# Gate and up projections of a four-FFN encoder step in seven block products a pair

## The chip, the cores and the metric

The kernel runs on one core of one Trainium2 chip. The metric is device time in microseconds, the median of several runs. Beside the timed runs there is one profiled execution, whose trace is read here. Engines: PE (TensorE, matmuls into PSUM), DVE (VectorE), ACT (ScalarE), POOL (GpSimd) and SP, which here only issues DMA transfers. Each engine works through its own list of instructions in order; a wait on a semaphore holds up everything behind it on that engine.

## What is computed

One step of a two-layer streaming encoder on 640 tokens (512 of a new stream, 8 x 16 of running streams), in float32:

```python
def swiglu(x, w_gate, w_up, w_down):
    return (jax.nn.silu(x @ w_gate) * (x @ w_up)) @ w_down

for layer in range(2):
    x = x + 0.5 * swiglu(rms_norm(x, ffn_norm1), ...)   # FFN 0 and 2
    x = x + mixer(rms_norm(x, mix_norm))                # latent attention, then window attention
    x = x + 0.5 * swiglu(rms_norm(x, ffn_norm2), ...)   # FFN 1 and 3
    # after layer 0: shared K/V for layer 1's attention
y = rms_norm(x, final_norm)
```

The model width is 1024 (8 tiles of 128), the FFN width 2816 (22 feature tiles of 128). The four FFNs are the bulk of the work. The change touches their gate and up products.

## The kernel before

Everything is kept transposed: features on the 128 partitions, 640 tokens along the free axis, in two halves of 320. Matmuls run on float32 values split in two parts: `hi` is the value rounded to the matmul's input format, `lo` is the rest. `mm3` (L354) makes each product of a weight tile and an activation tile from three matmuls, hi x lo, lo x hi and hi x hi, into one PSUM sum.

**Weights.** They come in units of one feature tile: 24 blocks of 128 x 128 in three pieces of 8 blocks (512 KB): gate, up and down. SP loads a piece into one of four raw slots (`load_piece`, L308). ACT copies it to its `hi` place (`split_hi`, L321), POOL subtracts to make `lo` (`split_lo`, L338), and SP may load the piece four places later once that subtraction is done (semaphore `w_lo`). Gate and up pieces go to `wa` (two places), down pieces to `wb` (four).

**Gate and up** (`pe_gate_up`, L543). For each feature tile and each half of the tokens PE makes gate and up, 8 x 3 matmuls each, into two of the four banks of `psa`. DVE multiplies both by the token's norm factor `rstd` (`dve_scaled`, L660, L667 and L668 are its two lines), ACT takes Silu of gate (L606), DVE multiplies (L674), ACT copies the high part of the product (L608), DVE subtracts for the low part (L676).

**Down** (`pe_down`, L566). Features are taken in pairs. For a pair PE makes 16 outputs (8 model tiles x 2 halves, `ORDER`), each 2 x 3 matmuls, in the four banks of `psb` in turn: output q waits until DVE has added output q - 4 to the residual stream (`x_upd`). `dve_out` (L684) is that update (L687).

**Order.** In `pe_ffn` (L584) the gate and up products of pair p come ahead of the down products of pair p - 1, so that the elementwise chain of a pair lies beside the next work of PE. The first pair of each FFN is written out ahead of the loop, since the norm ends beside it. DVE's list in `dve_ffn` (L690) has the four scaled, multiplied and split half tiles of pair p, then the 16 updates of pair p - 1. Each engine's list is written out by hand; nothing is scheduled by a planner. Semaphore counts are worked out with `at(it, step, value)`: a value that grows by `step` in each turn of the loop.

Of the kernel before, what the change touches and what calls it, by code (L numbers as in the profile page):

```python
# [77 lines left out]
FIRST_PIECE = [sum(len(x) for x in PIECES[:u]) for u in range(len(UNITS) + 1)]  # L78
UNIT_OF = {name: [u for u, (n, _) in enumerate(UNITS) if n == name] for name, _ in UNITS}
# [37 lines left out]
GU = 2 * FT  # L117
# [41 lines left out]
def program(nc, a, ctx):  # L159
    sb = lambda name, cols, dt=F32: ctx.enter_context(nc.sbuf_tensor(name, [P, cols], dt))  # L160
    sem = lambda name: ctx.enter_context(nc.semaphore(name))

# [15 lines left out]
    acts = sb("acts", 2 * 4 * T, F32R)  # L178
    x = xs[:, :].rearrange("p (d t) -> p d t", t=T)
# [6 lines left out]
    ut = work[:, 4480:5120].rearrange("p (s t) -> p s t", t=HT)  # L186
    eps, eps_q = consts[:, EPS_COL:EPS_COL + 1], consts[:, EPS_COL + 1:EPS_COL + 2]
# [60 lines left out]
        "n_hi", "n_lo", "n_sq", "n_own", "n_sum", "n_std", "n_rstd", "n_gain"))  # L248
    warmed, warm_zero, warm_copy = sem("warmed"), sem("warm_zero"), sem("warm_copy")
# [43 lines left out]
    def used(u, j):  # L293

        name = UNITS[u][0]
        k = u - UNIT_OF[name][0]
        if name.startswith("ffn"):
            if j < 2:
                return gu_mm, GU * int(name[3]) + 2 * (k + 1)
            return out_mm, OUT_BASE[name] + N_OUT * (k // 2 + 1)  # L300
        if name == "wo":
            return out_mm, OUT_BASE[name] + OUT_USED[k]
        if name == "swao":
            return out_mm, OUT_BASE[name] + DT + (6, 3, 8)[k]
# [16 lines left out]
    def split_hi(act, u, j, it=None):  # L321

        p = FIRST_PIECE[u] + j
        act.wait_ge(landed[p % RAW_SLOTS], at(it, 48, 16 * (p // RAW_SLOTS + 1)))
        if SLOT_BEFORE[u, j]:
            s, v = used(*SLOT_BEFORE[u, j])
            if it is not None:

                name = UNITS[u][0] if UNITS[u][0].startswith("ffn") else UNITS[u - 1][0]
                k = u - UNIT_OF[name][0]  # L330
                s, v = (gu_mm, GU * int(name[3]) + 2 * (k - 1)) if j < 2 else (
                    out_mm, OUT_BASE[name] + N_OUT * ((k - 4) // 2 + 1))
            act.wait_ge(s, at(it, 8 if j < 2 else 32, v))
# [4 lines left out]
    def split_lo(pool, u, j, it=None):  # L338
        p = FIRST_PIECE[u] + j
        pool.wait_ge(w_hi, at(it, 12, p + 1))  # L340
        n = PIECES[u][j] * P
        hi, lo = slots(u, j)
        nc.gpsimd.tensor_tensor(lo[:, 0:n], raw[:, (p % RAW_SLOTS) * PIECE:(p % RAW_SLOTS) * PIECE + n],  # L343
                                hi[:, 0:n].bitcast(F32), ALU.subtract).then_inc(w_lo, 1)

# [8 lines left out]
    def mm3(ps, w, xx, first, last):  # L354

        nc.tensor.matmul(ps, w[0], xx[1], start=first, stop=False)  # L356
        nc.tensor.matmul(ps, w[1], xx[0], start=False, stop=False)  # L357
        return nc.tensor.matmul(ps, w[0], xx[0], start=False, stop=last)  # L358
# [69 lines left out]
    def act_start(act):  # L428
# [136 lines left out]

    def pe_down(pe, i, it, cc):  # L566
        u0 = UNIT_OF[f"ffn{i}"][0]
        base = OUT_BASE[f"ffn{i}"]
        pe.wait_ge(w_lo, at(it, 12, FIRST_PIECE[u0] + 6 * cc + 6))
        for q in range(N_OUT):  # L570
            d, h = ORDER[q]
            pe.wait_ge(x_upd, at(it, 32, base + 16 * cc + q - 3))
            if d == 0:
                pe.wait_ge(act_split, at(it, 8, GU * i + 4 * cc + 3 + h))
# [5 lines left out]
            if i == 3 and it is None and q == 11:  # L580
                pe.wait_ge(up_out, 4 * GU)
                pe_norm_sum(pe, N_FINAL, 0)

    def pe_ffn(pe, i, bank_free):  # L584
# [6 lines left out]
        with pe.Fori(0, FFN_LOOPS) as it:  # L591
            for cc in range(2):
                for off in (2 + 2 * cc, 3 + 2 * cc):
                    for h in range(2):
                        pe_gate_up(pe, i, it, off, h)
                pe_down(pe, i, it, cc)
        pe_down(pe, i, None, FT // 2 - 1)

    def act_gate_up(act, i, it, off):

        if i or off >= 2:
            act.wait_ge(out_mm, at(it, 32, OUT_BASE[f"ffn{i}"] + N_OUT * max(off // 2 - 1, 0)))
        for h in range(2):
            n = at(it, 8, GU * i + 2 * off + h + 1)
# [4 lines left out]

    def act_ffn(act, i):  # L610
        u0 = UNIT_OF[f"ffn{i}"][0]

        def tile_step(it, off):
            follows = u0 + off + 1 < len(UNITS)
            if i == 0 and it is None and off < 2:
                pass
            elif it is None and off == 0 and i != 2:
                act_std(act, N_FFN[i], 1)
            elif follows:
                split_hi(act, u0 + off + 1, 0, it)  # L620
                split_hi(act, u0 + off + 1, 1, it)
            early = it is None and off == 0 and i != 2
            if early and i:
                split_hi(act, u0 + 1, 2)
            act_gate_up(act, i, it, off)
            if follows and not early:
                split_hi(act, u0 + off + 1, 2, it)
        for off in range(2):
            tile_step(None, off)
        with act.Fori(0, FFN_LOOPS - 1) as it:  # L630
            for off in range(2, 6):
                tile_step(it, off)
        for off in range(FT - 4, FT):
            tile_step(None, off)

    def pool_ffn(pool, i):
        u0 = UNIT_OF[f"ffn{i}"][0]
        for off in range(2):
            for j in range(2 if i == 0 and off == 0 else 0, 3):
                split_lo(pool, u0 + off + 1, j)  # L640
        with pool.Fori(0, FFN_LOOPS - 1) as it:
            for off in range(2, 6):
                split_lo_unit(pool, u0 + off + 1, it)
        for off in range(FT - 4, FT):
            if u0 + off + 1 < len(UNITS):
                split_lo_unit(pool, u0 + off + 1)
# [7 lines left out]
    def sp_loop(sp, i):  # L654
        u0 = UNIT_OF[f"ffn{i}"][0]
        with sp.Fori(0, FFN_LOOPS) as it:
            for off in range(2, 6):
                load_unit(sp, u0 + off, it)

    def dve_scaled(dve, i, it, off, h):  # L660

        n = GU * i + 2 * off + h
        dve.wait_ge(gu_mm, at(it, 8, n + 1))
        if n >= 2:
            dve.wait_ge(act_split, at(it, 8, n - 1))
        banks = psb[:, 2 * h:2 * h + 2, 0:HT] if i == 0 and it is None and off == 1 else psa[:, 2 * h:2 * h + 2, 0:HT]
# [3 lines left out]
    def dve_product(dve, i, it, off, h):  # L670
        n = GU * i + 2 * off + h
        dve.wait_ge(up_out, at(it, 8, n + 1))
        dve.wait_ge(silu_done, at(it, 8, n + 1))
        nc.vector.tensor_tensor(ut[:, h, :], gt[:, h, :], ut[:, h, :], ALU.mult).then_inc(prod_done, 1)  # L674
        dve.wait_ge(act_hid, at(it, 8, n + 1))
        nc.vector.tensor_tensor(act_lo[:, off % 4, half(h)], ut[:, h, :],  # L676
                                act_hi[:, off % 4, half(h)].bitcast(F32), ALU.subtract).then_inc(act_split, 1)

    def dve_gate_up(dve, i, it, off):
        for h in range(2):  # L680
            dve_scaled(dve, i, it, off, h)
            dve_product(dve, i, it, off, h)
# [7 lines left out]
    def dve_ffn(dve, i, after):  # L690

        base = OUT_BASE[f"ffn{i}"]
        if i != 2:
# [3 lines left out]
            dve_scaled(dve, i, None, 0, 0)  # L697
# [29 lines left out]
    def pe_weights(pe, u):  # L727
        pe.wait_ge(w_lo, FIRST_PIECE[u] + len(PIECES[u]))
# [516 lines left out]
    def dve_prompt(dve):  # L1245
# [79 lines left out]
    def pe_kv(pe):  # L1325
        for g in range(8):
# [3 lines left out]
            bank = pe_bank(pe, "kv", g, [(up_out, 2 * GU)])  # L1330
# [514 lines left out]

    def sp_start(sp):
# [174 lines left out]
    def _(sp):  # L2021
# [14 lines left out]
        sp_sampled_bias(sp)  # L2036
# [228 lines left out]
```

## Time and profile before

| | us |
|---|---|
| median of 3 runs | 2534.16 |
| lowest, highest | 2527.32, 2539.27 |
| the profiled execution | 2525.54 |
| its span, first to last instruction | 2523.7 |
| PE busy | 2455.3 (97%) |
| DVE, POOL, ACT busy | 1155.6, 881.4, 767.8 |
| mean granted clock of PE | 0.995 |

Busy time counts any instruction under way on an engine. Matmuls overlap: one takes 0.31 us in the rows, but they start closer together than that, so the number of matmuls in a stretch tells more than the mean of one.

### The profile page before, as it was taken

To read this page: it belongs to the slowest core of one execution; us is meant where nothing else is said; L and a number is where in the kernel's file an instruction comes from. 1 tells how busy PE (TensorE), PEld (TensorE's weight loads), DVE (VectorE), ACT (ScalarE), POOL (GpSimd) and SP (SyncE) were. 2 spreads that over 40 slices of the span, in tenths; PEclk is the share of its full clock that TensorE was granted. 3 is DMA by queue.
4 is the path that set the end of the run, shared out by engine and by line. 5 is a ranking of instruction groups with operands and counts; after the bars stand their busy time and mean duration, and the time that the engine had idled before them with its cause. 6 is when DMAs were issued, how large, how long until landed. Compare 5 with 4: busy or idle time off the path is not lost.

```text
span 2523.7 us, 42391 instructions
## 1 busy us (share of the span) xinstructions
PE 2455.3 (97%) x16448; PEld 2340.2 (93%) x16448; DVE 1155.6 (46%) x2378; ACT 767.8 (30%) x1505; POOL 881.4 (35%) x592
## 2 busy tenths in 40 slices
PE   8999999998999999999999999999999999999997
PEld 8999999987666999999999999999986899999997
DVE  6434343665355453434346434343455464343435
ACT  6121222423255332121215222222246432222223
POOL 2333333443123334242424433333245243333332
PEclk9999999999999999999999999999999999999998
DMA  5222223234242122222222321212123122222211
GB/s 171 76 75 75 75 75 91 94 137 158 80 149 82 59 76 83 67 79 70 77 73 76 93 91 58 91 58 90 52 105 104 40 93 76 75 75 75 75 50 42
DMA packets 72607, 210.80 MB, mean 84 GB/s; under 512 B 7681, under 2 KB 22049, under 8 KB 71745
## 3 DMA queue, kind: packets, MB, share of 16 engines
q1 hardware_dynamic: 72512, 209.55, 26.3%
q8 instruction: 58, 0.95, 0.2%
q14 instruction: 37, 0.30, 0.0%
HBM read 191.22 MB, written 18.30 MB: 83 GB/s over the span
## 4 chain that ended last, share of the span: by engine, by line
PE 88%; DVE 4%; issue 2%; ACT 2%; POOL 1%; SPq 1%; DMA 1%; DVEq 0%; ACTq 0%; POOLq 0%
PE psa L356 17%; PE psa L357 17%; PE psa L358 17%; PE psb L356 10%; PE psb L357 10%; PE psb L358 10%; DVE split L479 1%; PE psb L1032 1%; PE psa L1168 1%; PE psa L1001 1%; PE psb L1187 1%; DVE work L404 1%; PE psb L1175 1%; PE psa L1002 1%; POOL wa L343 1%
## 5 line engine op out<-in xcount | busy, mean ns | idle before, releaser
L356 PE MATMUL psa<-split,wa 128*128 128x320 f32 (+1 forms) x3040 | 944.5, 311 | 24.4 <-DVE split L479 16.8
L358 PE MATMUL psa<-split,wa 128*128 128x320 f32 x3024 | 935.8, 309 | 0.0
L357 PE MATMUL psa<-split,wa 128*128 128x320 f32 x3024 | 935.7, 309 | 0.0
L343 POOL TENSOR_TENSOR wb<-raw,wb 128x1024 fp32r<-128x1024 f32 (+1 forms) x99 | 235.4, 2378 | 1205.6 <-ACT wb L335 1178.4
L356 PEld LDWEIGHTS psa<-split,wa 128*128 128x128 f32 x3040 | 573.9, 189 | 28.5 <-DVE wa L461 9.6
L357 PEld LDWEIGHTS psa<-split,wa 128*128 128x128 f32 x3024 | 570.8, 189 | 0.9 <-issue 0.2
L358 PEld LDWEIGHTS psa<-split,wa 128*128 128x128 f32 x3024 | 570.5, 189 | 0.0
L343 POOL TENSOR_TENSOR wa<-raw,wa 128x1024 fp32r<-128x1024 f32 x205 | 490.4, 2412 | 169.8 <-ACT wa L335 169.8
L356 PE MATMUL psb<-acts,wb 128*128 128x320 f32 x1440 | 447.4, 311 | 1.9 <-DVE xs L687 1.7
L687 DVE SCALAR_TENSOR_TENSOR xs<-psb,xs 128x320 f32<-128x320 f32 x720 | 341.3, 488 | 229.6 <-PE psb L358 229.6
L357 PE MATMUL psb<-acts,wb 128*128 128x320 f32 x1440 | 444.7, 309 | 0.0
L358 PE MATMUL psb<-acts,wb 128*128 128x320 f32 x1440 | 444.6, 309 | 0.0
L667 DVE TENSOR_TENSOR work<-psa,work 128x320 f32<-128x320 f32 x174 | 85.4, 491 | 703.8 <-PE psa L358 703.7
L606 ACT ACTIVATE work<-work 128x320 f32<-128x320 f32 x176 | 83.0, 471 | 651.7 <-DVE work L667 651.7
L356 PEld LDWEIGHTS psb<-acts,wb 128*128 128x128 f32 x1440 | 270.6, 188 | 6.2 <-DVE xs L687 6.0
L357 PEld LDWEIGHTS psb<-acts,wb 128*128 128x128 f32 x1440 | 270.6, 188 | 0.2
L358 PEld LDWEIGHTS psb<-acts,wb 128*128 128x128 f32 x1440 | 270.6, 188 | 0.0
L335 ACT ACTIVATE wb<-raw 128x1024 fp32r<-128x1024 f32 (+1 forms) x101 | 104.9, 1039 | 467.7 <-PE psb L358 467.7
L335 ACT ACTIVATE wa<-raw 128x1024 fp32r<-128x1024 f32 x211 | 211.8, 1045 | 105.7 <-PE psb L358 43.9
L674 DVE TENSOR_TENSOR work<-work 128x320 f32<-128x320 f32 x176 | 174.2, 990 | 44.6 <-ACT work L606 44.6
L608 ACT ACTIVATE acts<-work 128x320 fp32r<-128x320 f32 x176 | 83.1, 472 | 200.9 <-DVE work L674 200.9
L676 DVE TENSOR_TENSOR acts<-work,acts 128x320 fp32r<-128x320 f32 x176 | 92.9, 528 | 94.6 <-ACT acts L608 94.6
(222 smaller groups left out, 2169.7 us busy)
## 6 DMA issues: line engine op xcount, KB each, us to landing
raw<-in_w SPq DMA_DIRECT2D x310, 512.0 KB, 3.9
park<-xs SPq DMA_DIRECT2D x2, 2560.0 KB, 9.0
work<-in_c_latT SPq DMA_DIRECT2D x8, 512.0 KB, 3.9
work<-in_c_lat SPq DMA_DIRECT2D x8, 512.0 KB, 3.6
xs<-park SPq DMA_DIRECT2D x1, 2560.0 KB, 14.5
xs<-park SPq DMA_DIRECT2D x2, 1280.0 KB, 5.5
y_out<-xs SPq DMA_DIRECT2D x8, 320.0 KB, 3.4
work<-v_park SPq DMA_DIRECT2D x8, 256.0 KB, 3.0
```

Of the source, the lines that this page charges most:

```text
L335: nc.scalar.activation(slots(u, j)[0][:, 0:n], raw[:, (p % RAW_SLOTS) * PIECE:(p % RAW_SLOTS) * PIECE + n], ACT.Copy).then_inc(w_hi, 1)
L343: nc.gpsimd.tensor_tensor(lo[:, 0:n], raw[:, (p % RAW_SLOTS) * PIECE:(p % RAW_SLOTS) * PIECE + n], hi[:, 0:n].bitcast(F32), ALU.subtract). ...
L356: nc.tensor.matmul(ps, w[0], xx[1], start=first, stop=False)
L357: nc.tensor.matmul(ps, w[1], xx[0], start=False, stop=False)
L358: return nc.tensor.matmul(ps, w[0], xx[0], start=False, stop=last)
L404: eng.tensor_tensor(acc[:, half(h)], acc[:, half(h)], sq[:, 3 * h + d % 3, :], ALU.add).then_inc(n_acc[h], 1)
L606: nc.scalar.activation(gt[:, h, :], gt[:, h, :], ACT.Silu).then_inc(silu_done, 1)
L608: nc.scalar.activation(act_hi[:, off % 4, half(h)], ut[:, h, :], ACT.Copy).then_inc(act_hid, 1)
L667: nc.vector.tensor_tensor(gt[:, h, :], banks[:, 0, :], rstd[:, half(h)], ALU.mult).then_inc(gate_out, 1)
L674: nc.vector.tensor_tensor(ut[:, h, :], gt[:, h, :], ut[:, h, :], ALU.mult).then_inc(prod_done, 1)
L676: nc.vector.tensor_tensor(act_lo[:, off % 4, half(h)], ut[:, h, :], act_hi[:, off % 4, half(h)].bitcast(F32), ALU.subtract).then_inc(act_s ...
L687: nc.vector.scalar_tensor_tensor(out=x[:, d, half(h)], in0=psb[:, q % 4, 0:HT], scalar=scale, in1=x[:, d, half(h)], op0=ALU.mult, op1=ALU. ...
```

## The change

Take a pair of feature tiles (two blocks of 128 columns, f = 0, 1), the model width in two halves of 512 (k = 0, 1), and the tokens in two halves (h = 0, 1). Gate and up are then each a product of 2 x 2 blocks, which before takes eight block products. The change makes them in seven, in Winograd's form of Strassen's product, for all pairs but the first of each FFN. The seven products are taken in the order `a11, a12, s1, s2, s3, a22, s4`, each for gate (m = 0) and up (m = 1): 14 products of 4 x 3 matmuls, instead of 192 matmuls now 168. The down products are as before.

- Weights: `s1` to `s4` are sums and differences of weight blocks. DVE makes them in the raw slots themselves (`sum_first`, `sum_second`, `sum_fourth`, 128 x 512 each); `s3` has a place of its own. Each of the 14 operands of a pair is converted by ACT (`operand_hi`) and subtracted by POOL (`operand_lo`), both 128 x 512, in a ring of 7 places. The pieces of a pair are now stored gate, gate, up, up, down, down. A raw slot with gate or up weights is freed only by POOL's operand 12 or 13.
- Activations: `t1, t2, t3, n4` are mixed blocks of the normed activations, made by DVE and ACT beside the first pair (`turn_first`, `turn_second`, `act_base`, `act_turn`).
- Results: products accumulate in PSUM onto sums that ACT has copied out before (`act_snap`, six a pair). DVE adds the snapshots to the banks (`dve_mixed`) and multiplies by `rstd` (`dve_unmixed`). Tiles come in the order `TILE`: (f, h) = (0,0), (1,1), (1,0), (0,1).
- For place, K and V of the shared projection are stored, overwritten, and read back after the third FFN's products; the sampled bias rows are loaded behind that; the bias tables move in `spare`; the unit that follows an FFN is split after its last pair.

The diff, cut to its core:

```diff
+TILE = [(0, 0), (1, 1), (1, 0), (0, 1)]
+RING = 7
     def load_piece(sp, u, j, it=None):
         p = FIRST_PIECE[u] + j
         if p >= RAW_SLOTS:
-            sp.wait_ge(w_lo, at(it, 12, p - RAW_SLOTS + 1))
+            place = ffn_place(p - RAW_SLOTS)
+            if place and place[2] < 4:
+                i, pair, n = place
+                sp.wait_ge(s_lo, at(it, 28, OPERANDS * i + OPS * (pair - 1) + 13 + n // 2))
+            else:
+                sp.wait_ge(w_lo, at(it, 4, N_SINGLE[p - RAW_SLOTS + 1]))
...
+    def operand_hi(act, i, it, pair, j):
+        kind, m, n = KINDS[j // 2], j % 2, OPS * (pair - 1) + j
+        if kind in ("a11", "a12", "a22"):
+            wait_landed(act, i, pair, m, HALVES[kind][0], it)
+        else:
+            second = kind in ("s2", "s4")
+            act.wait_ge(s_sum if second else s_first, ...)
+        if n >= RING:
+            act.wait_ge(gu_mm, at(it, 28, GU * i + 4 + n - RING + 1))
...
+        nc.scalar.activation(ring_hi[:, (j + RING_AT[i]) % RING, :], operand(i, pair, kind, m), ACT.Copy).then_inc(s_hi, 1)
...
+    def pe_products(pe, i, it, pair):
+        for j in range(OPS):
+            kind, m, r = KINDS[j // 2], j % 2, (j + RING_AT[i]) % RING
+            pe.wait_ge(s_lo, at(it, 28, OPERANDS * i + OPS * (pair - 1) + j + 1))
+            if kind == "a11":
+                bank = psa[:, 2 * m, 0:HT]
+                pe.wait_ge(up_out, at(it, 8, PRODS * i + 4 * pair - 1 + m))
...
+            for k in range(QUARTER):
...
+                last = mm3(bank, (ring_hi[:, r, lot(k, P)], ring_lo[:, r, lot(k, P)]), (hi[:, k, :], lo[:, k, :]),
+                           fresh and k == 0, k == QUARTER - 1, not fresh)
+            last.then_inc(gu_mm, 1)
...
+    def act_pair(act, i, it, pair, follows=True):
+        u0 = UNIT_OF[f"ffn{i}"][0] + 2 * pair
+        o = lambda j: operand_hi(act, i, it, pair, j)
+        after = lambda j: follows and operand_hi(act, i, it, pair + 1, j)
...
+        act_prod(act, i, it, pair, 0)
+        o(12)
+        act_snap(act, i, it, pair, 2)
+        o(13)
+        act_snap(act, i, it, pair, 3)
+        act_snap(act, i, it, pair, 4)
+        act_snap(act, i, it, pair, 5)
+        act_silu(act, i, it, pair, 1)
+        split_hi(act, u0, 2, it)
+        act_prod(act, i, it, pair, 1)
+        act_silu(act, i, it, pair, 2)
+        split_hi(act, u0 + 1, 2, it)
+        after(0)
+        after(1)
+        act_prod(act, i, it, pair, 2)
+        act_silu(act, i, it, pair, 3)
+        after(2)
+        after(3)
+        act_prod(act, i, it, pair, 3)
+        after(4)
+        after(5)
...
+    def pool_pair(pool, i, it, pair, follows=True):
+        u0 = UNIT_OF[f"ffn{i}"][0] + 2 * pair
+        for j in range(6, OPS):
+            operand_lo(pool, i, it, pair, j)
+        split_lo(pool, u0, 2, it)
+        split_lo(pool, u0 + 1, 2, it)
+        if follows:
+            for j in range(6):
+                operand_lo(pool, i, it, pair + 1, j)
...
+    def dve_tile(dve, i, it, pair, c):
+        f, h = TILE[c]
+        if c != 2:
+            dve_mixed(dve, i, it, pair, c)
+        dve_unmixed(dve, i, it, pair, c)
+        if c < 3:
+            dve_product(dve, i, it, pair, c, c % 2, (2 * pair + f) % 4, h)
...
-    def dve_ffn(dve, i, after):
+    def dve_ffn(dve, i, after, free):
...
+        turn_first(dve, i)
+        dve_scaled(dve, i, 1, 0)
+        dve_whole(dve, i, 1, 0)
+        turn_second(dve, i)
+        dve_scaled(dve, i, 1, 1)
+        dve_whole(dve, i, 1, 1)
+        for k in range(QUARTER):
+            turn_lo(dve, i, "t2", k)
+        for m in range(2):
+            for kind in ("s3", "s1"):
+                sum_first(dve, i, None, 1, m, kind)
...
+        def pair_step(it, pair, follows):
+            for m in range(2):
+                sum_second(dve, i, it, pair, m)
+            for m in range(2):
+                sum_fourth(dve, i, it, pair, m)
+            for c in range(3):
+                dve_tile(dve, i, it, pair, c)
+            if follows:
+                for kind in ("s3", "s1"):
+                    sum_first(dve, i, it, pair + 1, 0, kind)
+            dve_tile(dve, i, it, pair, 3)
+            for q, (d, h) in enumerate(ORDER):
+                dve_out(dve, base, it, N_OUT * (pair - 1), q, d, h, 0.5)
...
+                if follows and q in (8, 11):
+                    sum_first(dve, i, it, pair + 1, 1, {8: "s3", 11: "s1"}[q])
...
     def sp_window(sp):
         load_unit(sp, U("swaq", 0))
+        sp.wait_ge(gu_mm, 3 * GU)
+        sp.wait_ge(stored, 32)
+        sp.dma_start(kv, a["kv_out"]).then_inc(kv_back, 16)
+        sp_sampled_bias(sp)
         load_unit(sp, U("swaq", 1))
```

## Rows read from the trace of the kernel before

**Rows 1.** The page: the span, and busy time by engine.

```profile
span 2523.7 us, 42391 instructions
PE 2455.3 (97%) x16448; PEld 2340.2 (93%) x16448; DVE 1155.6 (46%) x2378; ACT 767.8 (30%) x1505; POOL 881.4 (35%) x592
```

**Rows 2.** The page: the chain that ended last, shares of the span by engine.

```profile
PE 88%; DVE 4%; issue 2%; ACT 2%; POOL 1%; SPq 1%; DMA 1%; DVEq 0%; ACTq 0%; POOLq 0%
```

**Rows 3.** Stretch, length, busy (count): PE, PEld, DVE, ACT, POOL; PE clock, DMA share, GB/s.

```profile
900.00:1100.00 200.00, 200.00 (x1366) 200.00 (x1365) 81.60 (x147) 47.73 (x70) 72.58 (x31) 1.00 0.27 84
```

**Rows 4.** DVE's instructions in order of time: start, us, operation, [idle before <-releaser].

```profile
951.72 0.49 DVE L667 TENSOR_TENSOR work<-psa,work 128x320 f32<-128x320 f32 x1 [6.55 <-PE psa L358]
952.13 0.48 DVE L668 TENSOR_TENSOR work<-psa,work 128x320 f32<-128x320 f32 x1
952.81 0.49 DVE L674 TENSOR_TENSOR work<-work 128x320 f32<-128x320 f32 x1 [0.21 <-ACT work L606]
...
966.21 0.48 DVE L668 TENSOR_TENSOR work<-psa,work 128x320 f32<-128x320 f32 x1
966.89 2.44 DVE L674 TENSOR_TENSOR work<-work 128x320 f32<-128x320 f32 x1 [0.21 <-ACT work L606]
...
978.12 0.49 DVE L687 SCALAR_TENSOR_TENSOR xs<-psb,xs 128x320 f32<-128x320 f32 x1 [0.39 <-PE psb L358]
...
994.05 0.49 DVE L667 TENSOR_TENSOR work<-psa,work 128x320 f32<-128x320 f32 x1 [6.64 <-PE psa L358]
```

**Rows 5.** What PE waited for in the whole span: us, times, longest.

```profile
PE psb L356 <- DVE xs L687: 1.7, 4, 0.4
```

**Rows 6.** POOL's instructions in the same stretch.

```profile
961.88 2.40 POOL L343 TENSOR_TENSOR wb<-raw,wb 128x1024 fp32r<-128x1024 f32 x1 [8.97 <-ACT wb L335]
964.24 4.75 POOL L343 TENSOR_TENSOR wa<-raw,wa 128x1024 fp32r<-128x1024 f32 x2
```

**Rows 7.** ACT's instructions in the same stretch.

```profile
960.76 1.04 ACT L335 ACTIVATE wb<-raw 128x1024 fp32r<-128x1024 f32 x1
966.32 0.47 ACT L606 ACTIVATE work<-work 128x320 f32<-128x320 f32 x1 [2.62 <-DVE work L667]
```

**Rows 8.** POOL and DVE early in FFN 0, in order of time.

```profile
50.35 5.02 POOL L343 TENSOR_TENSOR wa<-raw,wa 128x1024 fp32r<-128x1024 f32 x2
52.46 0.65 DVE L674 TENSOR_TENSOR work<-work 128x320 f32<-128x320 f32 x1 [0.21 <-ACT work L606]
```

**Rows 9.** What the queue of weight loads waited for: us, times, longest.

```profile
SPq L315 <- POOL wb L343: 1252.4, 86, 21.2
SPq L315 <- POOL wa L343: 470.5, 183, 43.8
```

**Rows 10.** Loads of weight pieces: KB each, us from issue to landing.

```profile
raw<-in_w SPq DMA_DIRECT2D x310, 512.0 KB, 3.9
...
DMA to landing us min/median/max: 2.3/3.9/10.9
```

**Rows 11.** Operations of other widths on DVE, POOL and ACT.

```profile
24.10 1.22 DVE L461 TENSOR_TENSOR wb<-raw,wb 128x1024 fp32r<-128x1024 f32 x1
473.09 0.87 POOL L404 TENSOR_TENSOR work<-work 128x320 f32<-128x320 f32 x1 [0.22 <-ACT work L394]
L1094 ACT ACTIVATE xs<-psb 128x512 f32<-128x512 f32 x16 | 9.5, 596 | 44.1 <-PE psb L1033 43.9 <-PE psb L1019 0.2
```

**Rows 12.** PE: the last matmul of a gate and up group.

```profile
951.37 0.31 PE L358 MATMUL psa<-split,wa 128*128 128x320 f32 x1
```

**Rows 13.** Slices of 2 us ahead of FFN 1 (columns as in rows 3).

```profile
872.00:874.00 2.00, 1.08 (x8) 0.81 (x6) 2.00 (x2) 0.00 (x0) 2.00 (x2) 1.00 0.11 14
874.00:876.00 2.00, 0.31 (x1) 0.31 (x2) 2.00 (x3) 0.00 (x0) 1.28 (x1) 0.80 0.68 248
876.00:878.00 2.00, 2.00 (x8) 1.80 (x8) 2.00 (x6) 0.00 (x0) 0.00 (x0) 0.50 0.66 225
878.00:880.00 2.00, 2.00 (x12) 1.80 (x11) 2.00 (x6) 1.24 (x3) 0.00 (x0) 0.85 0.09 37
```

More of the change, by code:

```diff
@@ L78, with ffn_place, piece @@
 FIRST_PIECE = [sum(len(x) for x in PIECES[:u]) for u in range(len(UNITS) + 1)]
+FFN_AT = {name: FIRST_PIECE[u] for u, (name, _) in reversed(list(enumerate(UNITS))) if name.startswith("ffn")}
+PAIRS = FT // 2
+def ffn_place(p):
+    for name, first in FFN_AT.items():
+        if first + 6 <= p < first + 6 * PAIRS:
+            return int(name[3]), (p - first) // 6, (p - first) % 6
+    return None
+SINGLE = [int(ffn_place(p) is None or ffn_place(p)[2] >= 4) for p in range(FIRST_PIECE[-1])]
+N_SINGLE = [sum(SINGLE[:p]) for p in range(len(SINGLE) + 1)]
+def piece(u, j):
+    name = UNITS[u][0]
+    k = u - UNIT_OF[name][0]
+    if name.startswith("ffn") and k >= 2:
+        return FIRST_PIECE[u - k % 2] + 2 * j + k % 2
+    return FIRST_PIECE[u] + j
 UNIT_OF = {name: [u for u, (n, _) in enumerate(UNITS) if n == name] for name, _ in UNITS}
@@ L344, in split_lo, with ring_before, first_piece, raw_half @@
                                 hi[:, 0:n].bitcast(F32), ALU.subtract).then_inc(w_lo, 1)
+    def ring_before(i, r):
+        first_half = r < 4
+        return gu_mm, GU * i + (2 if first_half == (i == 0) else 4)
+    def first_piece(i, pair, m, f):
+        return FFN_AT[f"ffn{i}"] + 6 * pair + 2 * m + f
+    def raw_half(i, pair, m, f, k):
+        first = first_piece(i, pair, m, f) % RAW_SLOTS * PIECE + k * PIECE // 2
+        return raw[:, first:first + PIECE // 2]
+    def operand(i, pair, kind, m):
+        return s3_of[m] if kind == "s3" else raw_half(i, pair, m, *HALVES[kind])
@@ L352, in split_lo_unit, with mm3 @@
             split_lo(pool, u, j, it)
[L354 to L358, printed above, removed]
+    def mm3(ps, w, xx, first, last, more=False):
+        nc.tensor.matmul(ps, w[0], xx[1], start=first, stop=False, skip_group_check=more)
+        nc.tensor.matmul(ps, w[1], xx[0], start=False, stop=False, skip_group_check=more)
+        return nc.tensor.matmul(ps, w[0], xx[0], start=False, stop=last, skip_group_check=more)
     def x_ready(eng, s, i):
@@ L628, in act_ffn @@
-        for off in range(2):
-            tile_step(None, off)
-        with act.Fori(0, FFN_LOOPS - 1) as it:
[L631 to L634, printed above, removed]
+        o = lambda j: operand_hi(act, i, None, 1, j)
+        if i != 2:
+            act_std(act, N_FFN[i], 1) if i else None
+            if i:
+                split_hi(act, u0 + 1, 2)
+        else:
+            split_hi(act, u0 + 1, 0)
+            split_hi(act, u0 + 1, 1)
```

376 lines of the change are left out of this document (280 added, 96 removed).

## Prediction

> **What bounds the kernel now.** I read the page's busy shares first, then the chain of waits, then busy time by stretch, then the timelines of single engines in one steady pair. TensorE (PE) is busy 97% of the span and holds 88% of the chain that ended last [rows 1, 2]. In a steady stretch of an FFN it never idles: 1366 matmuls in 200 us, so 0.1464 us each, at full clock [rows 3]. A pair of feature tiles is 288 of them (192 for gate and up, 96 for down): 42.2 us, and VectorE's (DVE's) rows repeat after 951.72 to 994.05 = 42.3 us [rows 4]. PE's whole wait for DVE's output updates is 1.7 us over four FFNs [rows 5]. The other engines have room: per pair GpSimd (POOL) has 6 subtractions of 2.40 us, ScalarE (ACT) 6 conversions of 1.04 us and 8 of 0.47 us, DVE 32 operations of 0.49 us [rows 4, 6, 7], that is 14.4, 10.0 and 15.7 us of 42.2.
>
> Two rows matter more than these sums. DVE's product of two SBUF tiles takes 0.49 us, but 2.44 us when POOL is in the middle of a subtraction (966.89): it ends 0.34 us after POOL's [rows 4, 6]. Where two POOL operations stand back to back, a waiting DVE operation gets in between (DVE 52.46, POOL's pair stretched from 4.75 to 5.02 us) [rows 8]. DVE operations that read PSUM show no such wait (966.21 ran at 0.48 us inside the same POOL operation). The second: the queue of weight loads waits for POOL for 1252 + 470 of 2524 us [rows 9], because a raw slot is freed by POOL's subtraction, and one 512 KB piece lands a median 3.9 us after issue, 2.3 at best [rows 10].
>
> **What is removed.** 24 matmuls a pair, in 40 pairs (10 in each of 4 FFNs): 3.51 us a pair, 140.5 us in all, if nothing else comes to bind. Matmuls that accumulate onto a kept sum are the same instruction; I take 0.1464 us for them too. The added work has no row at its width, 512 columns. Between the rows at 320 and 1024 columns it lies at 0.47 to 1.04 us for ACT (0.60 for a 512-wide copy from PSUM), 0.87 to 2.40 for POOL, 0.49 to 1.22 for DVE [rows 4, 6, 7, 11]; in proportion to width I take 0.63, 1.31 and 0.69. Per pair then POOL has 14 x 1.31 + 2 x 2.40 = 23.1 us, ACT 14 x 0.63 + 2 x 1.04 + 14 x 0.47 = 17.5, DVE 8 x 0.69 + 38 x 0.49 = 24.1, all under PE's 264 x 0.1464 = 38.65. By sums PE stays the bound. What decides is the order in which the queues hold these operations.
>
> **The walk through one steady pair.** Time 0 is the start of product 0; product j ends at 1.757 x (j + 1) (12 matmuls), and its consumer starts 0.2 us later (the last matmul of a group issues at 951.37, the next group so at 951.52, and DVE starts at 951.72) [rows 4, 12]. Up to product 9 everything is early: operand 12 is subtracted on POOL by about 14.2 and wanted at 21.1; the snapshots follow their products by 0.7 us and have a product's length. Then one chain begins:
> Product 9 ends 17.6; ACT's last snapshot 17.8 to 18.25; DVE adds it (18.3 to 18.8) and scales, one pitch of 0.41 behind (951.72 to 952.13 [rows 4]), to 19.2; Silu of tile 1 to 19.7. Only then does ACT's queue reach the conversion of the first down piece, d0 (19.65 to 20.7); POOL subtracts it 20.8 to 23.2. The third raw piece of the next pair (up weights, u0) goes into d0's slot, so its load is issued at 23.3 and lands at 27.2. Next in ACT's queue stand operands 0 and 1 of the next pair, operand 1 reads u0 (27.3 to 27.9), and behind it stands the conversion of tile 2's product (to 28.3). DVE's residual of tile 2 waits for that: asked for at 28.35. POOL by then works on the next pair's operands (d1 to 27.95, operand 0 to 29.25, operand 1 to 30.85), so the residual ends at 29.6 and the 512-wide difference behind it at 31.4 (30.85 + 0.54), the sum at 32.0. Then tile 3, two additions and two scalings, to 33.6, and only then the first output update of the down phase, done at 34.1.
> PE meanwhile finished the products at 24.6 and started the down products of the pair before. It has four banks, so outputs 0 to 3 run to 24.6 + 4 x 0.878 = 28.1, and output 4 wants update 0. It gets it at 34.2. PE idles 6.1 us in each pair that has a successor. Before, DVE does nothing but output updates there, 0.49 us of each 0.88 [rows 4].
> Bounds of this term: without a single POOL wait on DVE's side the chain ends 2.0 us earlier (4.1 us of idling); with the load landing in 2.3 instead of 3.9 too, 2.5 us; a load of the longest kind (10.9 [rows 10]) would make it 13, which I don't expect in every pair. I take 6.1: the median load, and POOL waits that follow from the queues.
>
> **The clock.** After PE had idled about 2.6 of 4 us (872 to 876) the granted clock fell to 0.5, which is 1.2 of 2.4 GHz, and from 874 to 880 came to 0.80, 0.50 and 0.85 in the three 2 us slices [rows 13]: 3.4 us at the lower level with PE busy nearly throughout, 1.65 us lost. After 6.1 us of idling I add 1.65 a pair; bounds 0 and 1.65.
> The Trainium skill ("TensorE: Matmul & The Clock Gate", section "HAM oscillation — how this bites in real kernels") says that a loop which idles TensorE once a turn falls to the lower clock in every turn and pays the return each time. The trace of before has the fall only at single gaps, no loop of them. By the rule the loss comes 36 times, 59 us; were it paid once for each FFN, about 7 us and the sum 53 us lower.
>
> **Sum for the steady pairs.** 38.65 + 6.1 + 1.65 = 46.4 us against 42.2: 4.2 us more in each of 36 pairs, +152 us. The last pair of each FFN has no successor, so no operand stands ahead of tile 2's conversion: DVE's residual, held by POOL's d1 to 28.3, lets tile 3 end at 29.9 and update 0 at 30.3; 2.2 us of idling, 1.3 us gained, 4 times: -5 us.
>
> **The first pair of each FFN.** Its 192 matmuls stay (28.1 us). Beside them DVE makes four mixed blocks (16 values, 16 residuals, 0.41 us pitch) and ACT their high parts. In DVE's order eight mixing operations and the low parts of t1 stand ahead of the scaling of half (1,0), eight more ahead of half (1,1), which empties the bank that product 1 needs. From the rows' durations DVE gets there at 31.8 and done at 32.7 where product 1 could start at 29.9 (2.9 us late); operands 3 to 5 stand on ACT behind Silu and product of that half (1.1 late); product 6 waits for its operand, whose sum stands behind the residuals of t3 and n4 (2.9); product 8 for a snapshot behind operand 12 (2). Together 9 us, 4 times: +36. Bounds: 0, if the pieces overlap better, and 16, if each of some five two-tile DVE operations there waits for a whole POOL operation of 1.31.
>
> **Moved, at nothing.** The conversion of the unit that follows an FFN now stands after its last pair: 3 x (1.04 + 2.40) = 10 us beside two down phases of 14 us. The shared K and V are read back on SP behind the last product of the third FFN: 1280 KB, two and a half weight pieces, so under 10 us at 3.9 each [rows 10], and the bias rows and a query unit's loads stand behind it on SP, all beside the same 28 us of PE. Without that cover it costs up to 10 us once.
>
> **Total.** 2525.5 (the profiled run's own time) + 152 - 5 + 36 = 2708.5. The median of the runs shown, 2534.2, lies 8.6 above the profiled run: 2717, which I round to 2715.
>
> **Rivals.**
> A, as forecast: 2620 to 2790, chance 0.62.
> B, the chain at its short end: no POOL waits (4.1 us), no fall of the clock, since idling is shorter: 42.75 a pair, +21 us; the last pairs gain 2 us more each, first pairs +30: about 2570. For it: DVE gets in between POOL operations [rows 8]. Against it: POOL has four operations in a row just there. Chance 0.17.
> C, not slower: one mechanism, the time from the end of product 9 to update 0. PE has 10.55 us of its own work to lay beside it (four products, four outputs), the removed matmuls give 3.51 more, so the change gains as soon as that chain is under 14.1 us; I have 16.6. With a load in 2.3 us and no POOL waits it is 13.0: idling 2.5 us, 1 us a pair gained: 2534 - 36 - 12 + 20 = 2506; wholly hidden, 2534 - 140 + 30 = 2424. For it: the median landing of 3.9 us has shorter ones beside it [rows 10]. Against: there a piece is loaded a unit ahead, here its slot is freed in the middle of the chain. Chance 0.15.
> D, worse: the chain also delays the next pair's products, since POOL's 23.1 us and DVE's 22 operations on two SBUF tiles (8 x 0.69 + 14 x 0.49 = 12.4 us) exclude each other for 35.5 us of a pair. With 2 us more a pair 2790 to 2830. Against: a pair of 46.4 us leaves 11 us free. Chance 0.06.
> The measurement tells 0.5% (13 us) from no change. C's slow edge and B's fast edge give 0.06 for within; faster 0.12; slower 0.82. The range, 2550 to 2790, holds A and most of B. A's own range is 2620 to 2790.
>
> **What would show it.** In the changed kernel PE waits for DVE's output updates some 36 times, about 6 us each, at output 4 of a down phase; granted clock under 0.9 in FFN stretches; ACT's operand conversions wait for the raw load; a pair's rows repeat after about 46 us. If pairs repeat at 38.7 us with PE at 97%, the chain was hidden and the forecast is wrong from the walk on; if PE idles at the start of a down phase without a fall of the clock, only the clock term goes; if it idles at products 6 to 12 instead, POOL is the bound (D).

## The result, and the profile after

The changed kernel takes 2747.1 us (median of 4 runs, 2742.3 to 2751.2) where the kernel before, on the same chip, takes 2531.8 (4 runs, 2527.3 to 2539.3): 1.085 times as long [1.081, 1.088], slower. Forecast were 2715 in a range of 2550 to 2790. The profiled execution took 2742.3 with a span of 2740.4, 216.7 more than before.

The page of the changed kernel: span, busy time by engine, and the chain that ended last (the answers to [rows 1, 2]).

```profile
span 2740.4 us, 45039 instructions
PE 2424.3 (88%) x15488; PEld 2294.0 (84%) x15488; DVE 1678.5 (61%) x3066; ACT 1044.6 (38%) x2225; POOL 1261.9 (46%) x992
issue 35%; PE 29%; POOL 20%; DVE 9%; ACT 3%; DMA 2%; SPq 1%; POOLq 0%; DVEq 0%; ACTq 0%
```

The 960 matmuls (16448 - 15488) are gone, and PE is busy for only 31 us less. PE's share of the chain fell from 88% to 29%; what took its place is POOL and "issue", time in which an engine waits for nothing that the profile shows. No engine but PE is busy over 61%.

What PE waited for (in total us, times, longest), and PE's rows that waited: first those of the first pair of FFN 1, then three of the waits at output 4 of a down phase, the last of them in a pair without a successor. Before, the first of these groups stood at 1.7 us in all [rows 5].

```profile
PE psb L492 <- DVE xs L1010: 203.4, 42, 5.7
PE psa L492 <- DVE work L926: 25.6, 8, 7.5
PE psa L492 <- POOL wa L454: 20.4, 8, 4.4
```

```profile
963.93 0.64 PE L492 MATMUL psa<-split,wa 128*128 128x320 f32 x1 [3.04 <-DVE work L926]
969.97 0.41 PE L492 MATMUL psa<-split,wa 128*128 128x320 f32 x1 [2.51 <-DVE work L926]
977.93 0.41 PE L492 MATMUL psa<-kvt_r,wa 128*128 128x320 f32 x1 [0.79 <-POOL wa L454]
985.99 0.61 PE L492 MATMUL psa<-spare_r,wa 128*128 128x320 f32 x1 [4.28 <-POOL wa L454]
...
1057.62 0.63 PE L492 MATMUL psb<-acts,wb 128*128 128x320 f32 x1 [5.35 <-DVE xs L1010]
...
1196.65 0.63 PE L492 MATMUL psb<-acts,wb 128*128 128x320 f32 x1 [5.37 <-DVE xs L1010]
...
1425.26 0.41 PE L492 MATMUL psb<-acts,wb 128*128 128x320 f32 x1 [1.92 <-DVE xs L1010]
```

From the wait at 1057.62 to the same wait at 1382.09 are seven pairs: 46.35 us each, 4.2 more than before. Stretches of the changed kernel (columns as in [rows 3]): a steady one, and the slices around the wait that ends at 1196.65.

```profile
1100.00:1300.00 200.00, 174.13 (x1110) 173.08 (x1111) 125.13 (x207) 65.28 (x125) 99.53 (x68) 0.92 0.19 65
...
1194.00:1196.00 2.00, 0.00 (x0) 0.00 (x0) 2.00 (x5) 0.17 (x1) 0.00 (x0) 1.00 0.00 0
1196.00:1198.00 2.00, 1.35 (x5) 1.35 (x6) 2.00 (x6) 2.00 (x5) 1.11 (x1) 0.50 0.00 0
...
1200.00:1202.00 2.00, 2.00 (x9) 2.00 (x9) 0.64 (x2) 0.00 (x0) 0.90 (x1) 0.50 0.00 0
1202.00:1204.00 2.00, 2.00 (x13) 2.00 (x12) 0.84 (x2) 0.00 (x0) 0.00 (x0) 0.80 0.00 0
```

In each of the 36 gaps the granted clock falls to 0.50 (1.2 of 2.4 GHz), and PE then works at it for 2.8 to 6.2 us; behind this gap for 6.2 us, in which it gets through 9 matmuls in 2 us where 13 to 14 went before. Of the 46.35 us, 38.65 are matmuls at full clock and 5.4 the gap; the other 2.3 I put down to the clock, which the run with work in the gap tests below.

Now why update 0 is late. DVE, ACT and POOL of the changed kernel in that same pair, whose product 0 starts at 1162.95 (columns as in [rows 4]).

```profile
1183.96 2.44 DVE L958 TENSOR_TENSOR acts<-work,acts 128x320 fp32r<-128x320 f32 x1 [0.75 <-ACT acts L808]
1186.33 0.88 DVE L947 TENSOR_TENSOR work<-psa,work 128x320 f32<-128x320 f32 x2
1187.41 0.49 DVE L953 TENSOR_TENSOR work<-work 128x320 f32<-128x320 f32 x1 [0.21 <-ACT work L800]
1190.81 1.51 DVE L958 TENSOR_TENSOR acts<-work,acts 128x320 fp32r<-128x320 f32 x1 [2.91 <-ACT acts L808]
1192.25 1.74 DVE L466 TENSOR_TENSOR wa_f<-raw 128x512 f32<-128x512 f32 x1
1193.91 0.68 DVE L468 TENSOR_TENSOR raw<-raw 128x512 f32<-128x512 f32 x1
...
1196.12 0.48 DVE L1010 SCALAR_TENSOR_TENSOR xs<-psb,xs 128x320 f32<-128x320 f32 x1
```

```profile
1182.53 1.04 ACT L407 ACTIVATE wb<-raw 128x1024 fp32r<-128x1024 f32 x1
...
1187.21 1.05 ACT L407 ACTIVATE wb<-raw 128x1024 fp32r<-128x1024 f32 x1
...
1189.79 0.63 ACT L449 ACTIVATE wa<-raw 128x512 fp32r<-128x512 f32 x1 [1.01 <-DMA raw<-in_w]
1190.32 0.46 ACT L808 ACTIVATE acts<-work 128x320 fp32r<-128x320 f32 x1
```

```profile
1183.65 2.41 POOL L415 TENSOR_TENSOR wb<-raw,wb 128x1024 fp32r<-128x1024 f32 x1 [5.42 <-ACT wb L407]
1188.34 2.41 POOL L415 TENSOR_TENSOR wb<-raw,wb 128x1024 fp32r<-128x1024 f32 x1 [2.28 <-ACT wb L407]
1190.71 2.73 POOL L454 TENSOR_TENSOR wa<-raw,wa 128x512 fp32r<-128x512 f32 x2
```

The reader is to see two kinds of lost time on DVE. It stands for 2.91 us because tile 2's product is converted on ACT behind d1 and operands 0 and 1 of the next pair (1187.21 to 1190.32), with 1.01 us of waiting for the load in between. And three operations run long: the two residuals (2.44 and 1.51, not 0.48), the 512-wide difference (1.74, not 0.69). Each long one ends just after one of POOL's: the first at 1186.40, POOL's at 1186.06; the residual of tile 2 0.35 us after POOL's, the difference, 512 wide, 0.55 us. The Trainium skill ("SBUF — State Buffer", section "SBUF: two separate sides") says that of a DVE operation with two SBUF inputs and a GpSimd operation the one that starts first has their common ports for its whole length. The trace agrees for these rows: the first residual ends 0.34 us after POOL's operation, as in [rows 4, 6].

### The profile page after: what moved, and what is told of

It reads as the page before. It is cut to its first block, busy times and chain, and to the rows that moved or that the text cites. A ratio compares the mean times of both kernels' runs of the same rounds, so it can differ in the third digit from the quotient of the medians.

```text
span 2740.4 us, 45039 instructions
## 1 busy us (share of the span) xinstructions
PE 2424.3 (88%) x15488; PEld 2294.0 (84%) x15488; DVE 1678.5 (61%) x3066; ACT 1044.6 (38%) x2225; POOL 1261.9 (46%) x992
## 4 chain that ended last, share of the span: by engine, by line
issue 35%; PE 29%; POOL 20%; DVE 9%; ACT 3%; DMA 2%; SPq 1%; POOLq 0%; DVEq 0%; ACTq 0%
POOL wa L454 15%; PE psb L492 4%; PE psb L493 4%; PE psb L494 4%; POOL wb L415 4%; PE psa L492 3%; PE psa L493 3%; PE psa L494 3%; DMA raw<-in_w 1%; PE psb L1393 1%; PE psa L1529 1%; DVE split L613 1%; PE psa L1362 1%; PE psb L1548 1%; PE psb L1536 1%
## 5 line engine op out<-in xcount | busy, mean ns | idle before, releaser
L454 POOL TENSOR_TENSOR wa<-raw,wa 128x512 fp32r<-128x512 f32 x480 | 660.1, 1393 | 636.1 <-ACT wa L449 634.7
L492 PE MATMUL psb<-acts,wb 128*128 128x320 f32 x1440 | 486.3, 338 | 203.5 <-DVE xs L1010 203.4
L492 PE MATMUL psa<-split,wa 128*128 128x320 f32 (+1 forms) x1440 | 454.9, 316 | 50.3 <-DVE work L926 25.6
L492 PEld LDWEIGHTS psb<-acts,wb 128*128 128x128 f32 x1440 | 300.1, 208 | 217.9 <-DVE xs L1010 217.6
L493 PE MATMUL psb<-acts,wb 128*128 128x320 f32 x1440 | 475.2, 330 | 0.0
L494 PE MATMUL psb<-acts,wb 128*128 128x320 f32 x1440 | 473.6, 329 | 0.0
L449 ACT ACTIVATE wa<-raw 128x512 fp32r<-128x512 f32 x480 | 290.8, 622 | 420.9 <-DVE raw L468 334.5
L493 PE MATMUL psa<-split,wa 128*128 128x320 f32 (+1 forms) x1424 | 445.8, 313 | 0.0
L494 PE MATMUL psa<-split,wa 128*128 128x320 f32 (+1 forms) x1424 | 445.5, 313 | 0.0
L492 PEld LDWEIGHTS psa<-split,wa 128*128 128x128 f32 x1440 | 275.8, 191 | 56.7 <-DVE work L926 28.1
L958 DVE TENSOR_TENSOR acts<-work,acts 128x320 fp32r<-128x320 f32 x176 | 212.9, 1210 | 170.2 <-ACT acts L808 161.6
L493 PEld LDWEIGHTS psb<-acts,wb 128*128 128x128 f32 x1440 | 300.2, 208 | 0.2
L494 PEld LDWEIGHTS psb<-acts,wb 128*128 128x128 f32 x1440 | 298.0, 207 | 0.0
L493 PEld LDWEIGHTS psa<-split,wa 128*128 128x128 f32 x1424 | 273.0, 192 | 0.8
L494 PEld LDWEIGHTS psa<-split,wa 128*128 128x128 f32 x1424 | 273.4, 192 | 0.0
L795 ACT ACTIVATE work<-psa 128x320 f32<-128x320 f32 x240 | 104.5, 435 | 276.1 <-PE psa L494 275.3
L934 DVE TENSOR_TENSOR work<-psa,work 128x320 f32<-128x320 f32 x160 | 74.3, 483 | 209.5 <-ACT work L795 209.5
L493 PE MATMUL psa<-spare_r,wa 128*128 128x320 f32 x640 | 201.8, 315 | 0.0
L494 PE MATMUL psa<-spare_r,wa 128*128 128x320 f32 x640 | 201.6, 315 | 0.0
```

The source lines that it names most:

```text
L449: nc.scalar.activation(ring_hi[:, (j + RING_AT[i]) % RING, :], operand(i, pair, kind, m), ACT.Copy).then_inc(s_hi, 1)
L454: nc.gpsimd.tensor_tensor(ring_lo[:, r, :], operand(i, pair, KINDS[j // 2], j % 2), ring_hi[:, r, :].bitcast(F32), ALU.subtract).then_inc( ...
L492: nc.tensor.matmul(ps, w[0], xx[1], start=first, stop=False, skip_group_check=more)
L493: nc.tensor.matmul(ps, w[1], xx[0], start=False, stop=False, skip_group_check=more)
L795: nc.scalar.activation(snap[:, n, :], psa[:, 2 * m, 0:HT], ACT.Copy).then_inc(snapped, 1)
L934: nc.vector.tensor_tensor((gt, ut)[m][:, c % 2, :], bank, snap[:, taken + m, :], ALU.add).then_inc(mixed, 1)
```

## The experiments

Two theories of the 5.4 us. W: several waits in a row, of which POOL's holds and DVE's and ACT's queue order are each a part. L: the late load, which holds ACT's queue and by it everything behind. Each ratio is to the kernel before, timed beside it.

**Tile 2's product ahead of the next pair's operands.** ACT's order only:

```
         split_hi(act, u0 + 1, 2, it)
+        act_prod(act, i, it, pair, 2)
         after(0)
         after(1)
-        act_prod(act, i, it, pair, 2)
```

> ACT converts tile 2's product ahead of operands 0 and 1 of the next pair, so that it no longer stands behind the raw load. Theory W (several waits stand in a row, and POOL's hold on DVE takes over where one is removed): the conversion ends 2.1 us earlier, but DVE's residual then meets POOL's subtraction of the second down piece, and the two 512-wide sums behind it meet the next pair's operands; the first output update comes 0.1 to 0.3 us earlier, 2735 to 2745 us. Rival L (the load in the chain is the cost): 2.1 us less a pair, 36 times 76 us, about 2670 us.

Measured: 2742.0, ratio 1.082 [1.080, 1.084], which the changed kernel's interval overlaps. L fails: with the load behind the product nothing is gained. DVE and POOL of this kernel show why.

```profile
1196.37 2.45 DVE L958 TENSOR_TENSOR acts<-work,acts 128x320 fp32r<-128x320 f32 x1 [0.75 <-ACT acts L808]
1198.74 1.75 DVE L466 TENSOR_TENSOR wa_f<-raw 128x512 f32<-128x512 f32 x1
1200.41 1.74 DVE L468 TENSOR_TENSOR raw<-raw 128x512 f32<-128x512 f32 x1
...
1196.05 2.42 POOL L415 TENSOR_TENSOR wb<-raw,wb 128x1024 fp32r<-128x1024 f32 x1 [2.28 <-ACT wb L407]
1198.41 3.19 POOL L454 TENSOR_TENSOR wa<-raw,wa 128x512 fp32r<-128x512 f32 x2
```

The residual now starts after 0.75 us of waiting for ACT instead of 2.91, runs into POOL's d1 and takes 2.45; the difference and the sum behind it are held once each (1.75, 1.74). The wait was replaced, not removed.

**The next pair's difference and sum behind outputs 4 and 6.** DVE's order only:

```
-            if follows:
-                for kind in ("s3", "s1"):
-                    sum_first(dve, i, it, pair + 1, 0, kind)
             dve_tile(dve, i, it, pair, 3)
...
+                if follows and q in (4, 6):
+                    sum_first(dve, i, it, pair + 1, 0, {4: "s3", 6: "s1"}[q])
```

> DVE makes the next pair's s3 and s1 of gate behind output updates 4 and 6 instead of ahead of tile 3. Theory W: tile 3 starts where the residual of tile 2 ends, 2.3 us earlier, so PE idles 3.1 instead of 5.4 us a pair: 36 x 2.3 = 82 us less, about 2665 us. Rival L (DVE only waits for the load and what it does behind it is hidden): no change, 2747 us.

Measured: 2661.6, ratio 1.051 [1.049, 1.053]; PE's wait for updates 136.3 us, a pair 43.9 (mean of 36). Two operations of 0.69 us, moved behind the updates, are worth 85 us, 2.4 in each of 36 pairs: PE's wait is 2.0 us shorter (3.4; W had 3.1), and less is lost to the clock behind it. Behind six of the 36 waits the granted clock stayed at 1.00 (at 1118.68, after 3.45 us of idling), and those pairs take 42.4 us.

**The residuals of tiles 1 and 2 read PSUM**, so that POOL should not hold them. Left out is the right residual: the source is a bank of another product.

```
+        if pair and c in (1, 2):
+            dve.wait_ge(gu_mm, ...)
+            source = psa[:, 0, 0:HT]
```

> The residuals of tiles 1 and 2 read a PSUM bank instead of the product in SBUF (they leave out the real residual), so POOL can't hold them. Theory W: the residual of tile 1 ends 2.0 us earlier, tile 2's chain follows until it meets the load of the up piece, tile 2's residual ends 1.0 us earlier and the difference behind it 1.7: PE idles 3.7 us, 36 x 1.7 = 61 us less, about 2685 us. Rival L (the load, not POOL's hold): the load leg is unchanged, 0 to 0.5 us a pair, 2730 to 2747 us.

Measured: 2664.5, ratio 1.052 [1.049, 1.054]; a pair 44.3 (mean of 36), so 2.1 us saved, some 20 us more in all than worked out: PE's wait fell to 3.7 as expected, and each pair lost some 0.4 us less to the clock. The 80 residuals that read PSUM took 0.49 us each, and DVE's busy time fell by 1678.5 - 1551.4 = 127 us, 1.6 us for each of them. So the hold is on the path, beside the queue order.

**Work for PE in the gap.** 32 matmuls whose result nobody reads, between outputs 3 and 4 of each down phase of the loop:

```
+            if it is not None and q == 4:
+                pe.wait_ge(up_out, ...)
+                for _ in range(32):
+                    nc.tensor.matmul(psa[:, 0, 0:HT], ...)
```

> 32 matmuls into a free PSUM bank (4.7 us, their sums unused) stand between outputs 3 and 4 of each down phase in the loops, where PE idles 5.4 us. Theory W with the clock term: the granted clock stays at full speed, and a pair loses the 46.35 - 38.65 - 5.4 = 2.3 us that the fall costs: 36 x 2.3 = 83 us less, 4 x 2.8 us more in the last pairs, which idle only 1.9: about 2675 us. Rival C (the lower clock is hidden, since DVE's updates are late anyway): no gain, 2747 + 11 = 2758 us.

Measured: 2688.3, ratio 1.061 [1.058, 1.063]. Its waits, and a steady stretch (columns as in [rows 3]):

```profile
PE psb L492 <- DVE xs L1014: 30.2, 41, 1.8
```

```profile
1000.00:1200.00 200.00, 196.44 (x1333) 195.12 (x1332) 131.11 (x215) 69.36 (x133) 106.57 (x73) 1.00 0.20 66
```

The clock stays at 1.00, and a pair takes 44.4 with useless work in the gap: the fall of the clock is worth 2.0 of the 2.3 us a pair, and in the changed kernel it comes every time. This is the rule that the prediction had from the Trainium skill ("TensorE: Matmul & The Clock Gate", section "HAM oscillation — how this bites in real kernels"): the changed kernel's trace agrees with it, with a fall in all 36 gaps of 5.4 us. The second edit's trace, with waits of 3.4 us, has it in 30 of 36.

**The first two edits together.**

> e1 and e2 together. Theory W: tile 2's residual ends 1.2 us earlier than in e2, but tile 3's two scalings (two SBUF tiles each) then meet the next pair's operands 0 and 1 on POOL, so that little is left: 0 to 0.6 us a pair below e2, 2640 to 2662 us. Rival L: the 2.1 us of the load and the two conversions come on top of e2, 2590 us.

Measured: 2673.0, ratio 1.053 [1.052, 1.055]: 11 us over W's range, and no gain on the second edit alone, whose interval overlaps. With ACT earlier, POOL has four operations in a row, and they hold tile 3's scalings, which read SBUF here (2.23 us for two, not 0.88). PE's wait for update 0 is mostly 3.2 to 3.3 us, hardly shorter than 3.4, and in most pairs a later update is late too (75 waits, not 47).

```profile
1168.39 2.23 DVE L947 TENSOR_TENSOR work<-work 128x320 f32<-128x320 f32 x2
...
1167.26 5.98 POOL L454 TENSOR_TENSOR wa<-raw,wa 128x512 fp32r<-128x512 f32 x4
```

W as it stood was too simple: with one holder out of the way, POOL's next operations held what still stood ahead of the first update. So in the next kernel the first updates come earlier, and what POOL may hold stands singly or in twos between updates.

**Updates between the steps of the tiles.** On DVE the updates of the pair before stand between the last tiles' steps, an update or more stands between product and residual of tiles 2 and 3, and all four differences and sums stand behind outputs 6 to 11. On ACT all six operands of the next pair stand behind the last product. The arithmetic is the changed kernel's. In DVE's order, from tile 3's additions on:

```
+            dve_mixed(dve, i, it, pair, 3)
+            out(0)
+            product(2, 0)
+            out(1)
+            dve_unmixed(dve, i, it, pair, 3)
+            out(2)
+            low(2)
+            out(3)
+            product(3, 1)
+            out(4)
+            out(5)
+            low(3)
```

> DVE's list puts tile 3's additions and the first output updates (both read PSUM) ahead of the operations that POOL can hold, one or two of these between updates; ACT converts tiles 2 and 3 ahead of all six operands of the next pair. Nothing is left out, and every operation is as before. Theory W (order alone makes the idling): update 0 comes at about 26 us of a pair, before PE wants it at 28.1; a pair takes 38.7 to 39.7 us, so 36 x (6.7 to 7.7) and 4 x 1.9 us less: 2460 to 2500 us. Rival P (POOL's 23.1 us and DVE's 12.4 us on two SBUF tiles, which exclude each other, leave too little room): the idling moves to the products or to later outputs and a pair stays over 43 us, above 2620 us.

Measured: 2462.0 (2458.4 to 2465.8), ratio 0.971 [0.969, 0.972]: faster than the kernel before. Its waits, its DVE rows in a steady pair, and a steady stretch:

```profile
PE psa L492 <- DVE work L922: 28.6, 8, 7.5
PE psa L492 <- POOL wa L454: 17.8, 5, 4.3
...
PE psb L492 <- DVE xs L1006: 2.7, 6, 0.6
```

```profile
1049.13 0.49 DVE L1006 SCALAR_TENSOR_TENSOR xs<-psb,xs 128x320 f32<-128x320 f32 x1 [0.39 <-PE psb L494]
1049.54 0.48 DVE L1050 TENSOR_TENSOR work<-work 128x320 f32<-128x320 f32 x1
1050.01 0.49 DVE L1006 SCALAR_TENSOR_TENSOR xs<-psb,xs 128x320 f32<-128x320 f32 x1
```

```profile
1000.00:1200.00 200.00, 200.00 (x1366) 200.00 (x1364) 148.74 (x237) 81.82 (x157) 130.27 (x82) 1.00 0.26 89
```

PE never idles in the stretch; 1366 matmuls in 200 us is [rows 3] again, and a pair takes 38.7 us (1009.33 to 1048.05). So the seven products need no more than order: DVE is busier than in the changed kernel (148.7 against 125.1 us of 200, in which more pairs now fall) and no longer in the way. Of the 40 x 3.5 = 140 us for the removed matmuls, 74 arrive; the waits that are left stand in the first pairs.

**The first pair.** Two tries at that rest, on top of the kernel above. One scales half (1,1) ahead of the second mixing and brings t2's high parts, the sums (s2 too) and the snapshots of products 2 and 3 forward:

```
-        turn_second(dve, i)
         dve_scaled(dve, i, 1, 1)
         dve_whole(dve, i, 1, 1)
...
+        turn_second(dve, i)
```

> e6, and in the first pair DVE scales half (1,1) ahead of the second group of mixing operations, makes the sums right behind it, ACT converts t2 ahead of that half's Silu and takes snapshot 2 ahead of Silu of tile 0; s2 of a pair is made at the end of the pair before. Theory W: of the 18 us that a first pair costs now, about 6 stay (product 6 waits for its operand some 2 to 4 us): 4 x 12 = 48 us less than e6, 2415 to 2450 us. Rival: DVE has no room in the first pair in any order, and 40 us or more of the 72 stay: within 30 us of e6.

Measured: 2463.0, ratio 0.970 [0.968, 0.972]: W is wrong here, nothing is gained. In FFN 1 product 0 still waits 3.01 us; the 4.02 us that product 1 waited in the kernel above are gone, but product 6 waits 9.27 instead of 4.20. PE, POOL and DVE of this kernel:

```profile
901.06 0.41 PE L492 MATMUL psa<-split,wa 128*128 128x320 f32 x1 [3.01 <-DVE work L922]
...
923.10 0.60 PE L492 MATMUL psa<-spare_r,wa 128*128 128x320 f32 x1 [9.27 <-POOL wa L454]
...
917.13 7.21 POOL L454 TENSOR_TENSOR wa<-raw,wa 128x512 fp32r<-128x512 f32 x2 [5.43 <-ACT wa L449]
...
915.62 1.69 DVE L1001 TENSOR_TENSOR spare_r<-spare,spare_r 128x320 fp32r<-128x320 f32 x4
...
920.45 1.28 DVE L480 TENSOR_TENSOR raw<-raw 128x512 f32<-128x512 f32 x2
```

The other also makes the mixed values of FFNs 1 to 3 earlier, between the first half tiles' scalings:

```
             dve_scaled(dve, i, 0, 0)
+            turn_first(dve, i)
             dve_scaled(dve, i, 0, 1)
...
         dve_whole(dve, i, 1, 0)
+        turn_third(dve, i)
         dve_scaled(dve, i, 1, 1)
```

> e7, and in FFNs 1 to 3 the eight values of t1 and t2 are made between the two scalings of the first half tiles, where DVE idles in e7 (881.0 to 885.4), t3 ahead of the scaling of half (1,1) and n4 behind the sums. Theory W (order alone): product 0 no longer waits 3 us for a bank, the wait of product 6 shrinks from 9.3 to 2 to 5 us, one fall of the clock goes: 3 x (7 to 11) us less than e7, 2430 to 2442 us. Rival (POOL's operands are held off by DVE's bursts there, whatever their order): product 6 still waits over 7 us, 2450 to 2463 us.

Measured: 2455.7 (2451.9 to 2456.5), ratio 0.970 [0.968, 0.972]: the rival's case. In FFN 1 product 0 no longer waits and product 1 waits 1.81 us, but product 6 still waits 7.21, and POOL's pair again takes 7.22. The medians of these two and of the kernel above are not told apart. Stage by stage, the profiled execution of this last kernel is some 9 us shorter than the interleaved kernel's in the first pairs of FFNs 1 to 3 (up to their first down product), and 7 us longer in the attention between FFN 0 and FFN 1, where the granted clock was 0.97 and not 0.99. No edit touches that stage, and the first edit's execution shows the same there (392 us, where the interleaved kernel's took 385).

## Right or wrong, step by step

The forecast was right in sign and cause, and 34 us short on the profiled run (2708.5 forecast, 2742.3); the first pairs, forecast 35 us too low, account for it.

- **A matmul at 0.1464 us, accumulating or not:** held; the interleaved kernel's 1366 in 200 us show it.
- **The walk:** held within 0.5 us at each step. From product 0: conversion of d0 at 19.6 (forecast 19.65), its subtraction 20.7 (20.8), operand 1 at 26.8 (27.3), tile 2's product converted by 27.8 (28.3), its residual by 29.4 (29.6), difference 31.0 (31.4), sum 31.6 (32.0), update 0 by 33.65 (34.1). The gap is 5.3 to 5.7 us in all 36 pairs, not 6.1. The load is a smaller part than the walk had it (1.01 us of waiting on ACT; the walk's bounds give a quick load 1.6).
- **The clock:** 2.3 us a pair by the sum, of which the filler took away 2.0; forecast 1.65, paid in each pair, as it was. That gap and clock together came out as forecast (7.7 us for 7.75) is luck: the one was 0.7 too long, the other 0.65 too small, some 24 us each over 36 pairs. The granted clock of the steady stretch, 0.92, is not under 0.9 as the prediction's sign had it.
- **Steady and last pairs:** 36 x (46.35 - 42.24) = 148 (forecast 152; before, a down phase starts at 972.64 and the next at 1014.88, 42.24 us apart); last pairs idle 1.92, -6.4 in all (-5).
- **The first pairs:** the term that was mis-sized. 216.7 - 148 + 6.4 - 3.7 (longer elsewhere) = 71 us where I put 36: about 22 in FFN 0, whose product 0 waits 7.5 us, 15 in FFN 2 and 17 in the other two, where I put 9 for each. In FFN 1 PE's four waits sum to 10.6: product 0 is 3.0 late, for which I charged nothing (the scaling of half (1,0) stands behind the first mixing), product 6 is 4.3 late where I had 2.9, products 1 and 4 near the forecast (2.5 and 0.8 for 2.9 and 1.1), product 8 not at all. And I charged no clock there. PE alone in that stretch (length, busy and count, granted clock, DMA share, GB/s):

```profile
962.00:966.00 4.00, 2.07 (x8) 0.73 0.00 0
966.00:970.00 4.00, 1.49 (x7) 0.84 0.00 0
970.00:974.00 4.00, 4.00 (x17) 0.59 0.00 0
...
986.00:990.00 4.00, 4.00 (x15) 0.50 0.00 0
990.00:994.00 4.00, 4.00 (x26) 0.85 0.01 4
```

  Their 73 matmuls take 15.6 us of busy time and would take 10.7 at 0.1464: about 4.9 us, which with 10.6 is most of this FFN's 17. No run took the clock alone away here.
- **Moved steps at nothing:** 3.7 us in all outside the FFN pairs, so nearly held, spread over the start, the attention and the window stage.
- **The rivals:** B fell with the holds (three of them in the chain, 4.0 us together) and the clock. C named the right lever: under 14.1 us from product 9 to update 0 the change gains; its means were wrong (a quick load), the order of DVE and ACT does it. D didn't come: no product from 6 to 12 of a steady pair is late.

What stays open is the first pair: the last kernel but one moved its waits between products, and what the last one took off (some 9 us in all, in one execution) is too little for the medians to tell.

## What to carry over

By sums every engine had room here, and still the time went from 2747 to 2462 us by order alone: in an in-order queue the operations that free the busiest engine's banks go ahead of those that another engine can hold. Before taking one wait out of a row of waits, work out who holds next; taken alone, the most visible one (2.91 us) was worth about nothing. And a gap of TensorE that recurs in a loop can cost more than its length: here 2.0 us on 5.4, since the granted clock fell in each.

## Not expected of the hardware

[rows 8] had shown that a waiting DVE operation gets in between two POOL operations. The other way round it need not be so. In the kernel of the first-pair section's first rows POOL asked at 917.13, while DVE ran 14 operations on two SBUF tiles, 0.40 us apart (the 512-wide last two 0.60), from 915.62 to 921.73. POOL's two operations, 2.73 us in the changed kernel's rows, took 7.21 and ended at 924.34, 2.61 us after the burst; the first alone took 5.73 and ended 1.13 us after it: as if neither had begun before the burst was over. In the last kernel it is the same (5.73 again). Why elsewhere in the same kernel the two engines seem to take turns was not tried.
